# Convolution layer: the high and low parts of the rows moved as one 512-column product into four banks

**Profiler page.** One profiled execution on the slowest core, in us unless ns is written; L12 is line 12 of the kernel. 1 busy time (PEld: TensorE's weight loads), 2 busy tenths in 40 slices (PEclk: granted clock), 3 DMA queues, 4 the chain that ended last, 5 costly groups with the idle time before them and its releaser, 6 DMA issues.

```text
span 1855.9 us, 25504 instructions
## 1 busy us (share of the span) xinstructions
PE 1834.1 (99%) x10128; PEld 1582.7 (85%) x10128; DVE 1119.7 (60%) x1997; ACT 935.2 (50%) x1111; POOL 574.8 (31%) x128
## 2 busy tenths in 40 slices
PE   9999999999999999999999999999999999999998
PEld 7888888889898888888888888899888888888887
DVE  7887788886877885222867222666522287852227
ACT  7655555454554554444554444444444445554443
POOL 0000000000000006887002978300687700068870
PEclk9999999999999999999999999999999999999999
DMA  9434433544343336555443555445655543365551
GB/s 365 159 136 176 165 137 140 210 178 159 114 159 134 122 141 230 200 188 197 172 159 142 204 194 191 159 182 202 230 190 198 186 162 134 135 230 189 200 185 65
DMA packets 53048, 325.55 MB, mean 175 GB/s; under 512 B 8624, under 2 KB 11056, under 8 KB 15568
## 3 DMA queue, kind: packets, MB, share of 16 engines
q1 hardware_dynamic: 45328, 310.49, 45.8%
q10 hardware_dynamic: 7616, 13.59, 2.2%
HBM read 323.02 MB, written 1.05 MB: 175 GB/s over the span
## 4 chain that ended last, share of the span: by engine, by line
PE 88%; DVE 8%; issue 1%; ACT 1%; DMA 1%; SPq 1%; ACTq 0%; DVEq 0%
PE project L1167 32%; PE output L1167 32%; PE turn L1581 5%; PE project L1581 5%; PE project L1587 2%; PE turn L1587 2%; PE turn L1399 2%; DVE wlo L2063 1%; PE output L1364 1%; PE output L1339 1%; DMA raw<-in_units 1%; DVE arena L2427 1%; DVE arena L2180 1%; PE output L1490 1%; PE turn L1318 1%
## 5 line engine op out<-in xcount | busy, mean ns | idle before, releaser
L1126 POOL TENSOR_TENSOR wlo<-raw,whi 128x2048 fp32r<-128x2048 f32 x124 | 574.6, 4665 | 1232.5 <-ACT whi L1650 1215.8
L1650 ACT ACTIVATE whi<-raw 128x2048 fp32r<-128x2048 f32 x289 | 547.1, 1910 | 332.2 <-PE project L1581 166.6
L1167 PE MATMUL project<-whi,XT 128*128 128x512 f32 x1376 | 451.7, 399 | 1.4 <-DVE arena L2213 0.9
L2063 DVE TENSOR_TENSOR wlo<-raw,whi 128x2048 fp32r<-128x2048 f32 x165 | 375.2, 2286 | 22.1 <-ACT whi L1650 21.4
L1167 PEld LDWEIGHTS project<-whi,XT 128*128 128x128 f32 x1376 | 258.4, 188 | 55.8 <-DVE wlo L2063 1.3
L1167 PE MATMUL output<-whi,YTh 128*128 128x512 f32 x736 | 288.4, 392 | 1.5 <-DVE YTl L2573 1.5
L1167 PE MATMUL output<-whi,YTl 128*128 128x512 f32 x736 | 287.1, 390 | 0.0
L1167 PE MATMUL output<-wlo,YTh 128*128 128x512 f32 x736 | 286.9, 390 | 0.0
L1167 PE MATMUL project<-wlo,XT 128*128 128x512 f32 x688 | 268.0, 390 | 0.0
L2866 DVE TENSOR_TENSOR arena<-project,arena 128x256 f32<-128x256 f32 x48 | 20.4, 425 | 409.5 <-ACT arena L2019 409.5
L1167 PE MATMUL project<-XT,whi 128*128 128x256 f32 x1184 | 219.0, 285 | 0.0
(11 more groups left out here) (293 smaller groups left out, 2341.0 us busy)
## 6 DMA issues: line engine op xcount, KB each, us to landing
raw<-in_units SPq DMA_DIRECT2D x290, 1024.0 KB, 4.8
arena<-in_ln_g ACTq DMA_DIRECT2D x8, 512.0 KB, 5.4
arena<-in_ln_b ACTq DMA_DIRECT2D x8, 512.0 KB, 7.1
raw<-in_units SPq DMA_DIRECT2D x2, 512.0 KB, 7.4
tok<-in_mem SPq DMA_DIRECT2D x1, 1024.0 KB, 14.4
arena<-in_x_t SPq DMA_DIRECT2D x1, 1024.0 KB, 18.1
xres<-in_x SPq DMA_DIRECT2D x1, 1024.0 KB, 14.2
arena<-in_mem_t ACTq DMA_DIRECT2D x1, 1024.0 KB, 4.7
```

Of the source, the lines that this page charges most:

```text
L1126: pool.tensor_tensor(wlo[:, slot, :], raw[:, slot, :], whi[:, slot, :], ALU.subtract).then_inc(lo_pool, 1)
L1167: mm = pe.matmul(out, x if x_stationary else w, w if x_stationary else x, start=start and i == 0, stop=stop and i == 2, skip_group_check=True)
L1650: act.activation(whi[:, slot, :], raw[:, slot, :], ACT.Copy).then_inc(hi_done, 1)
L2063: dve.tensor_tensor(wlo[:, slot, :], raw[:, slot, :], whi[:, slot, :], ALU.subtract).then_inc(lo_dve, 1)
```

**Old kernel.**

- time, median of 3 runs (lowest to highest): 1858.86 us (1857.52 to 1862.98)
- the profiled execution: its own time, and its span: 1858.07 us, 1855.9 us
- granted TensorE clock, mean over the span: 1.00
- PE busy: 1834.1 us (99%)
- DVE busy: 1119.7 us (60%)
- ACT busy: 935.2 us (50%)
- POOL busy: 574.8 us (31%)
- convolution's six projections, stretch 1222.7 to 1291.8 us: PE busy throughout

**Computes.**

```python
def conv_mixer(x, w_in, conv_w, w_out):          # x 1 x 256 x 1024, w_in 1024 x 3072
    b, c, u = jnp.split(x @ w_in, 3, axis=-1)
    z = lax.conv_general_dilated(c * u, conv_w[:, None, :], window_strides=(1,),
                                 padding=[(CONV_WIDTH - 1, 0)],
                                 dimension_numbers=('NWC', 'WIO', 'NWC'),
                                 feature_group_count=D_MODEL)
    return (b * z) @ w_out
```

**Patch.** Of the six projections all but the first (cc of features 0 to 511) take the form that `mlp1` has. The high weights stay in TensorE while the high and low rows of one feature tile, which lie side by side in `XT`, move through as 512 columns; the low weights then multiply the high rows, 256 columns, into the right half of the same bank. Each tile of 128 features by 256 rows gets a bank of its own (PP[0], PT[0], PP[1], PT[1]), whose two halves have still to be added. ScalarE copies the right halves to SBUF and VectorE adds the left ones to them, which frees the bank; the products with `cc` and `cz` then read SBUF. The next user of PT waits for both pairs of banks (`wait_bank`).

```diff
@@ def conv
-            project(("conv_w_in", 0), 1024 + j * 512, "cc", feature_major=True)
-            project(("conv_w_in", 0), 2048 + j * 512, "cu", feature_major=True, j=j)
-            project(("conv_w_in", 0), j * 512, "cb", feature_major=True, j=j)
+            project(("conv_w_in", 0), 1024 + j * 512, "cc", feature_major=True, wide=j == 1)
+            project(("conv_w_in", 0), 2048 + j * 512, "cu", feature_major=True, j=j, wide=True)
+            project(("conv_w_in", 0), j * 512, "cb", feature_major=True, j=j, wide=True)
@@ TensorE
+            def wide_unit(n, slot, g, u, t):
+                wait_lo(pe, n)
+                if u == 0:
+                    wait_bank(t)
+                    wait_bank(t + 1)
+                begin[0] = True
+                wh = whi[:, slot, :].rearrange("p (k c) -> p k c", k=4)
+                wl = wlo[:, slot, :].rearrange("p (k c) -> p k c", k=4)
+                for m in range(4):
+                    b, ms = m // 2, slice(m * P, (m + 1) * P)
+                    bank = (PP, PT)[m % 2][b]
+                    if u == 0 and m % 2 == 0:
+                        pe.wait_ge(p_evac[b], g)
+                    for k in range(4):
+                        mm = pe.matmul(bank[:, :], wh[:, k, ms], XT[:, 4 * u + k].rearrange("p a s -> p (a s)"),
+                                       start=u == 0 and k == 0, stop=False, skip_group_check=True)
...
+                    for k in range(4):
+                        mm = pe.matmul(bank[:, S:2 * S], wl[:, k, ms], XTh[:, 4 * u + k, :], start=False,
+                                       stop=u == 1 and k == 3, skip_group_check=True)
+                    if u == 1 and m % 2 == 1:
+                        mm.then_inc(p_done[b], 1)
+                if u == 1:
+                    wide_last[:] = [g]
@@ def wait_bank(t)
+                if wide_last:
+                    g = wide_last.pop()
+                    for b in range(2):
+                        pe.wait_ge(p_evac[b], g + 1)
@@ ScalarE
+            def right_halves_of(part, b, g):
+                act.wait_ge(p_evac[b], g)
+                act.wait_ge(p_done[b], g + 1)
+                act.activation(part[:, 2 * b, :], PP[b][:, S:2 * S], ACT.Copy).then_inc(act_own, 1)
+                last.own()
+                act.activation(part[:, 2 * b + 1, :], PT[b][:, S:2 * S], ACT.Copy).then_inc(wide_ready, 1)
+                last.other(wide_ready, nth("wide"))
@@ ScalarE, post
+                    elif tag == "cc" and f["wide"]:
+                        right_halves_of(cc, b, g)
+                    elif tag == "cu":
+                        right_halves_of(cu, b, g)
                     elif tag == "cb":
+                        right_halves_of(cy, b, g)
                         act.wait_ge(v2a, nth("v2a"))
@@ VectorE, post
+                elif tag == "cc" and f["wide"]:
+                    for b in range(2):
+                        add_halves(cc, b, g)
                 elif tag == "cu":
                     for b in range(2):
-                        dve.wait_ge(p_evac[b], g)
-                        dve.wait_ge(p_done[b], g + 1)
+                        add_halves(cu, b, g)
                         x = slice(2 * b, 2 * b + 2)
-                        dve.tensor_tensor(cu[:, x, :], cc[:, x, :], PP[b][:, :].rearrange("p (a s) -> p a s", a=2),
-                                                     ALU.mult).then_inc(p_evac[b], 1)
-                        last.other(p_evac[b], g + 1)
+                        dve.wait_ge(*last.at)
+                        dve.tensor_tensor(cu[:, x, :], cc[:, x, :], cu[:, x, :], ALU.mult).then_inc(dve_own, 1)
+                        last.own()
...
                 elif tag == "cb":
                     for b in range(2):
-                        dve.wait_ge(p_done[b], g + 1)
+                        add_halves(cy, b, g)
                         x = slice(2 * b, 2 * b + 2)
-                        dve.tensor_tensor(cy[:, x, :], cz[:, x, :], PP[b][:, :].rearrange("p (a s) -> p a s", a=2),
-                                                     ALU.mult).then_inc(p_evac[b], 1)
-                        last.other(p_evac[b], g + 1)
                         dve.wait_ge(*last.at)
-                        dve.tensor_copy(st[:, 95:96], st[:, 94:95]).then_inc(v2a, 1)
+                        dve.tensor_tensor(cy[:, x, :], cz[:, x, :], cy[:, x, :], ALU.mult).then_inc(v2a, 1)
                         last.other(v2a, nth("v2a"))
...
+            def add_halves(part, b, g):
+                dve.wait_ge(wide_ready, nth("wide"))
+                for x, bank in enumerate((PP[b], PT[b])):
+                    ins = dve.tensor_tensor(part[:, 2 * b + x, :], bank[:, 0:S], part[:, 2 * b + x, :], ALU.add)
+                    if x:
+                        ins.then_inc(p_evac[b], 1)
+                        last.other(p_evac[b], g + 1)
...
```

More of the change, by code:

```diff
@@ L139, in flush, with pieces @@
             late.pop(0)()
-    def pieces(w, col, tag, src="X", feature_major=False, **f):
+    def pieces(w, col, tag, src="X", feature_major=False, wide=False, **f):
         g = n["p"]
@@ L147, in one @@
         def one(u, ahead=True, between=(), turned=False, split=None, halved=False):
-            f = dict(g=g, u=u, src=src, fm=feature_major, turned=turned, split=split)
+            f = dict(g=g, u=u, src=src, fm=feature_major, turned=turned, split=split, wide=wide, t=n["t"])
             if halved:
@@ L161, in scalar_post @@
             fields = dict(g=g, tag=tag, src_n=n["src"], heads=len(heads), quad=n["quad"], qk=n["qk"], scaled=scaled,
-                          squares_last=squares_last, **f)
+                          squares_last=squares_last, wide=wide, **f)
             n["qk"] += tag == "qk"
@@ L972, in build @@
         v_scaled, warm_ready = sem("v_scaled"), sem("warm_ready")
-        conv_hi, conv_lo = sem("conv_hi"), sem("conv_lo")
+        conv_hi, conv_lo, wide_ready = sem("conv_hi"), sem("conv_lo"), sem("wide_ready")
         act_own, dve_own = sem("scalar_own"), sem("vector_own")
@@ L1145, in _ @@
             begin = [False]
+            wide_last = []
             split_need = {}
@@ L1235, in project_unit @@
                 return mm
+            def wide_unit(n, slot, g, u, t):
[14 more added lines that the diff above has]
+                                       start=u == 0 and k == 0, stop=False, skip_group_check=True)
+                        if begin[0]:
+                            mm.then_inc(unit_begun, 1)
+                            begin[0] = False
+                    for k in range(4):
[5 more added lines that the diff above has]
+                    wide_last[:] = [g]
             def output_pair(n, slot, work, XH, XL, k0, first=False):
@@ L1414, in _ @@
                             wait_turned("B", whole=f["u"] == 1)
+                    if f.get("wide"):
+                        wide_unit(f["n"], f["n"] % RING, f["g"], f["u"], f["t"])
+                        continue
                     xs = (YTh, YTl) if f["src"] == "M" else (XTh, XTl)
@@ L1637, in _ @@
             last = Last(act_own)
-            cnt = dict.fromkeys(("v2a", "a2v", "src", "sq", "qk", "d", "e", "z", "ev", "ln", "gate", "os"), 0)
+            cnt = dict.fromkeys(("v2a", "a2v", "src", "sq", "qk", "d", "e", "z", "ev", "ln", "gate", "os", "wide"), 0)
             def nth(name):
@@ L2322, in post @@
                         last.other(conv_lo, 2 * f["j"] + b + 1)
+            def add_halves(part, b, g):
[5 more added lines that the diff above has]
+                        last.other(p_evac[b], g + 1)
+                    else:
+                        ins.then_inc(dve_own, 1)
+                        last.own()
             def scan(G, x):
```

**Estimate beforehand.** The prediction took TensorE to bound the kernel where the change acts. Waits at four boundaries, 7.9 us in all, less a gain of 1.6 us made it 6.3 us slower: 1865.2 us, range 1861.5 to 1868.5.

**Effect.** Run time stayed within half a per cent, up by 0.32%.

With the change the kernel takes 1864.44 us (median of 6 runs, 1863.72 to 1865.66) against 1858.17 us of the kernel before (6 runs): ratio 1.0032, 95% interval 1.0021 to 1.0042. It is slower by 6.3 us. The profiled execution took 1863.72 us, its span is 1861.9 us.

The account below looks back on a forecast made before the run.

Parts of the forecast that it names:

- the price of one instruction in three: Five changed projections on TensorE: two matmuls replace three, 0.350 us against 0.360, over 160 steps a gain of 1.6 us.
- sized a boundary from the MLP loop: Wide projection following a wide one: read-out of 1.65 us exposed, 1.85 us with signal and weight load, at four boundaries.
- the extra 0.5 us behind cb of the first half: At that boundary, VectorE late from two weight splits and a ScalarE copy between read-outs: about 0.5 us more.
- The two delays it feared: Behind cb of the first half: VectorE's two weight splits (4.50 us) and ScalarE's copy between read-outs, together about 0.5 us.
- The way to the other side: At each boundary, TensorE's queued work and weights leave only about 1 us of read-out exposed: about 1861.3 us.
- the last projection adds no wait: Behind the last cb: the output product uses other banks, so no wait is added.
- a loss of over 0.3%: Whole kernel slower by more than 0.3%: chance 0.60, against 0.37 within 0.3% and 0.03 faster.
- The forecast time of 1865.2 us: Whole kernel: 6.3 us slower, from 7.9 us of waits less 1.6 us gained; range 1861.5 to 1868.5.

**Why the prediction was right.**

The main cause of the outcome is the new wait of a wide projection for both pairs of banks of the wide one ahead of it. It leaves TensorE idle for 1.92 to 1.94 us at four boundaries, and restarting costs 0.08 us more each time, 8.0 us in all. With that wait split, so that the first tile waits for the first pair and the third tile for the second, and all else of the change kept, the kernel took 1857.27 us instead of 1864.44. With the wait put into the kernel before, without the four-bank product, it took 1862.90 us instead of 1858.18. The wait and the new form were thus each moved without the other.

- The prediction said that the change moves as many columns as before and saves only the price of one instruction in three: 0.360 us for three matmuls of 256 columns against 0.350 us for one of 512 and one of 256, 1.6 us in all. That held: a wide projection lasts 11.21 us without its gap, the old one 11.52. The duration column (0.28 us for 256 columns, 0.39 us for 512) would have said something else: 3 x 0.28 = 0.84 us against 0.67, or 27 us for the 160 steps. Durations overlap here (a matmul shown with 0.28 us is followed by the next after 0.120 us); the distance of starts is what a stream costs.
- The page of the Trainium skill "TensorE: Matmul & The Clock Gate", section "Back-to-back issue gap", gives for a single warm gap the columns at 2.4 GHz plus 2.5 ns; of a stream of weight loads and matmuls it says that both set the distance. By the single gap the removed matmul would be worth 2.5 ns, an estimate of 0.4 us for 160 of them; the trace of this stream has 10 ns, and the trace decides.
- The prediction sized a boundary from the MLP loop of the same kernel, where the same read-out can be seen, hidden under another product: 0.20 us to the first copy and 1.45 us to the end of the last addition. With an estimate for the signal back and the weights it had 1.85 us. Measured are 1.92 to 1.94 (0.26 us to the first copy, 1.44 to the end of the last addition, 0.24 from there to the first matmul), and 0.08 us more in the first four matmuls, so about 2.0 us. The estimate was 0.15 us short at each of four places.
- The step that was wrong is the extra 0.5 us behind cb of the first half, for VectorE's two weight splits and ScalarE's copy between its read-outs. That boundary has a gap of 1.92 us like the others. The splits ended at 1255.86, just as the first copies had made their halves ready, and ScalarE was through with the copy into YTh when the second pair was done, at 1257.90. The prediction had the order of the work right and the arrival of each part wrong by a few tenths. The two delays it feared are real elsewhere: with the read-out made longer (each copy made three times, 1875.71 us) the copy into YTh held the second pair up by 1.3 us, and with a wait for each pair by itself VectorE's two weight splits held the first pair up by 1.0 us. That this error and the one above nearly cancel is luck: 4 x 1.85 + 0.5 = 7.9 us against 8.0.
- The way to the other side that it named, that TensorE hides half of the read-out with work already in its queue, did not happen: the first weight load after the wait begins 0.21 us behind the last addition, and the whole 1.92 to 1.94 us are exposed.
- It said that the last projection adds no wait, since the output product uses other banks. So it was: that product begins at 1297.24, with no gap.
- It gave 0.60 to a loss of over 0.3%. The measured ratio of 1.0032 lies just above that line, and its interval, 1.0021 to 1.0042, on both sides of it: that the kernel is slower is clear, that it is so by over 0.3% is not. The forecast time of 1865.2 us was reckoned from a median of 1858.86 before, which six runs put at 1858.17; the forecast difference of 6.3 us is the one measured.

VectorE and ScalarE have 7.2 and 5.4 us more to do. That this alone costs next to nothing is shown by the run with the split wait, which keeps all of it; it showed up in one place there, a wait of 1.0 us behind two weight splits, since VectorE serves both.

**What to carry to other kernels.**

When a product spreads over all the banks that the next one needs, ask at which of its matmuls each bank is complete, and let the next product wait for each bank where it first writes it: one wait for all puts the whole read-out of the last bank on the path, here 2 us each time, against a gain of 0.3 us for the product. A form that works in one loop works there because another product lies behind it; copied to a place where the same product follows, it has to be priced with its read-out exposed. And a gain in matmuls is counted in columns and in distances of starts, not in durations.

**What the runs showed of the hardware.**

- In these streams, which load new weights for every matmul, three matmuls of 256 columns cost 0.360 us from start to start, and one of 512 with one of 256 cost 0.350 us (0.2325 and 0.1175), so that a removed matmul is worth about 10 ns. Of these, 7.5 ns are 0.2325 against twice 0.120 us, and 2.5 ns are the other matmul, 0.1175 against 0.120; why that one is shorter no run shows.
- The granted clock fell behind long gaps, but their length alone does not decide it. In the change's profiled execution it is 1.00 behind idle times of 1.75 to 1.78 us. With the read-out made longer, TensorE was idle for 3.16, 4.43, 3.13 and 3.13 us; behind the first, the second and the fourth of these the clock fell to 0.50 (1.2 GHz), 0.7 to 1.1 us after the work had resumed, and that cost about 1.55 us a time; behind the third it stayed at 1.00. The page of the Trainium skill "TensorE: Matmul & The Clock Gate", section "What's actually happening", says that throttled to half is the array's default state, and that activity releases the throttle; the rows agree with the level, 0.50, and with the way back to 1.00.
- The clock fell at another place too, far from the convolution. Behind eight transposes and a wait of about 1.5 us it went to 0.50 at about 582.2 us in the profiled executions of two kernels, the change with the wait split and the kernel before with the wait put in; these two executions, 1858.90 and 1864.40 us, lie 1.6 and 1.5 us above the medians of their kernels. Behind the same wait the profiles of the kernel before and of the change have 1.00. So a single execution does not settle a difference of that size.
